# First stage of an encoder trunk: split products with the weights stationary against plain float32 with the token tiles stationary

## The diff under test

The split of x, of the down-projection weights and of the query projection's weights goes; these products are done in plain float32. For keys and values, a tile of 128 tokens is the stationary operand and the 288 columns of the weights move, so that tokens lie on partitions: the sum of squares comes from one ScalarE pass per tile, the power is one number per token, scaling and rotation are done per token on VectorE, and the 128x128 blocks are turned back by TensorE transposes. The latent is split into high and low parts when it is read from the turned banks. The down-projection of the queries stands behind the last tile. The query projection waits for its norm, loads its weights after the down-projection, and its results leave by ScalarE (plain lanes), VectorE (rotary lanes) and GpSimd (rounded copy). The own window of x is copied on the chip, where it was read by a second transfer. From the keys on the program is the same but for some waits.

Core of the diff (declarations, layouts and most removed lines are left out):

```diff
+        wkv_f, wq_f = region(74, ("wkv_f", [P, NK, KV_COLS], F32), ("wq_f", [P, NK, Q_RANK], F32))
+        [uq_f] = region(94, ("uq_f", [P, PAIRS, NQ * 2 * P], F32))
...
+        x01 = raw[:, 0:2, :].rearrange("p s n -> p (s n)").rearrange("p (k n) -> p k n", k=NK)
+        KV_BANKS = 3
+        def x_tile(t, k):
+            if t < 2:
+                return x01[:, k, tok[t]]
+            return raw[:, t, tok[k]]
+        def kv_bank(t):
+            return bank[t % KV_BANKS]
+        def kv_turns(t):
+            return bank[3 + t % 2]
...
+            with nc.allow_non_contiguous_dma(reason="eight positions a partition"):
+                sp.dma_start(pos_i[:], positions).then_inc(pos_in, 16)
+            sp.dma_start(cols[:], cols_in).then_inc(cols_arrived, 16)
+            ks = [slice(0, NK // 2), slice(NK // 2, NK)]
+            for h in range(2):
+                sp.dma_start(wkv_f[:, ks[h], :], wkv[h]).then_inc(wkv_in[h], 16)
+                load(h)
+            for item in range(2, TILE_ITEMS):
                 load(item)
+            for h in range(2):
+                sp.dma_start(wq_f[:, ks[h], :], wq[h]).then_inc(wq_in[h], 16)
+            sp.wait_ge(cq_ps, 1)
+            for i in range(PAIRS):
+                sp.dma_start(uq_f[:, i, :], uq[i]).then_inc(uq_in[i], 16)
+                if i == 3:
+                    load(UKV_ITEM[0])
...
-            for k in range(NK):
-                wait_lo(pe, X_ITEM[k])
-                wait_lo(pe, WD_ITEM[k])
-                ends = dict(start=k == 0, stop=k == NK - 1)
-                for h in range(2):
-                    x = (x_hi[:, k, halves[h]], x_lo[:, k, halves[h]])
-                    for m in range(NKV):
-                        s = slice(Q_RANK + P * m, Q_RANK + P * (m + 1))
-                        ins = product(bank[3 * h + m][:], (wd_hi[:, k, s], wd_lo[:, k, s]), x, **ends)
-                        if k == NK - 1:
...
+            def key_tile(t):
+                if t >= KV_BANKS:
+                    pe.wait_ge(kv_scaled, t - KV_BANKS + 1)
+                for k in range(NK):
+                    if t == 0 and k % (NK // 2) == 0:
+                        pe.wait_ge(wkv_in[k // (NK // 2)], 16)
+                        wait_raw(pe, k // (NK // 2))
+                    elif t >= 2 and k == 0:
+                        wait_raw(pe, t)
+                    ins = mm(kv_bank(t)[:, 0:KV_COLS], x_tile(t, k), wkv_f[:, k, :], start=k == 0, stop=k == NK - 1)
+                ins.then_inc(ckv_ps, 1)
+            def turn_tile(t):
+                pe.wait_ge(kv_scaled, t + 1)
+                if t >= 2:
+                    pe.wait_ge(ckv_lo_done, t - 1)
+                for m in range(NKV):
+                    ins = nc.tensor.transpose(kv_turns(t)[:, tok[m]], kv_s[:, t % 2, tok[m]], ident[:])
+                if t % 4 == 3:
+                    pe.wait_ge(rope_done, t + 1)
+                    ins = nc.tensor.transpose(kv_turns(t)[:, tok[NKV]], rot[:, t - 3:t + 1, :].rearrange("p t d -> p (t d)"),
+                                              ident[:])
+                ins.then_inc(kv_turned, 1)
+            def query_down():
+                for m in range(NQ):
+                    for k in range(NK):
+                        if m == 0 and k % (NK // 2) == 0:
+                            pe.wait_ge(wq_in[k // (NK // 2)], 16)
+                        ins = mm(bank[6][:, WIN * m:WIN * (m + 1)], wq_f[:, k, tok[m]], x01[:, k, wide],
+                                 start=k == 0, stop=k == NK - 1)
+                ins.then_inc(cq_ps, 1)
...
             def queries(i):
+                pe.wait_ge(uq_in[i], 16)
+                if i == 0:
+                    pe.wait_ge(cq_done, 1)
+                if i == 1:
+                    pe.wait_ge(kv_scaled, 6)
+                if i >= 2:
+                    pe.wait_ge(q_rot_done, i - 1)
+                    pe.wait_ge(qn_f_done, i - 1)
+                for part, dst in enumerate((plain_bank[i % 2], rope_bank[i % 2])):
                     for k in range(NQ):
+                        s = slice(WIDE * k + P * part, WIDE * k + P * (part + 1))
+                        ins = mm(dst[:, wide], uq_f[:, i, s], cq[:, k, :],
+                                 start=k == 0, stop=k == NQ - 1)
                 ins.then_inc(q_ps, 1)
+            key_tile(0)
+            pe.wait_ge(consts_made, 2)
+            turn_tables()
+            for t in range(1, NT):
+                key_tile(t)
+                turn_tile(t - 1)
+            query_down()
+            turn_tile(NT - 1)
+            pe.wait_ge(tab_done, 1)
+            pe.wait_ge(cq_squared, 1)
+            column_sums(R_Q, bank[7], lambda m, cs: cq_square[:, m, cs], NQ, WIN)
+            spread_roots(R_Q, bank[7], WIN)
             queries(0)
             queries(1)
...
+            act.wait_ge(ang_done, 1)
+            activate(absr[:], ang[:], ACT.Abs).then_inc(act_steps, 1)
+            activate(sines[:, :, 0:LANES], ang[:], ACT.Sin, scale=-1.0)
+            activate(sines[:, :, LANES:ROPE], ang[:], ACT.Sin)
+            act.wait_ge(act_steps, 1)
+            for d in range(2):
+                ins = activate(cosines[:, :, LANES * d:LANES * (d + 1)], absr[:], ACT.Sin,
+                               bias=cols[:, C_HALF_PI:C_HALF_PI + 1], scale=-1.0)
+            ins.then_inc(tables_done, 1)
+            def kv_squares(t):
+                act.wait_ge(ckv_ps, t + 1)
+                if t:
+                    act.wait_ge(kv_squared, t)
+                activate(junk[:], kv_bank(t)[:, 0:KV_RANK], ACT.Square, scale=1.0 / math.sqrt(KV_RANK),
+                         accum_out=kv_square[:, t:t + 1]).then_inc(kv_squared, 1)
+            def ckv_high(t):
+                act.wait_ge(kv_turned, t + 1)
+                for m in range(NKV):
+                    ins = activate(ckv_hi[:, m, tok[t]], kv_turns(t)[:, tok[m]], ACT.Copy,
+                                   scale=cols[:, C_GKV + m:C_GKV + m + 1])
+                if t % 4 == 3:
+                    for q in range(4):
+                        ins = copy(kr[NOPE:QK, tok[t - 3 + q]], kv_turns(t)[ROPE * q:ROPE * (q + 1), tok[NKV]])
+                ins.then_inc(ckv_hi_done, 1)
+            def rotary_keys(b):
+                for j in range(2):
+                    ins = copy(k_hi[NOPE:QK, b, j, :], kr[NOPE:QK, :])
+                ins.then_inc(kr_hi_done, 1)
+            def plain_queries(i):
+                act.wait_ge(q_ps, i + 1)
+                for j in range(2):
+                    ins = copy(qs_f[0:NOPE, 2 * i + j, :], plain_bank[i % 2][NOPE * j:NOPE * (j + 1), wide])
+                ins.then_inc(qn_f_done, 1)
+            kv_squares(0)
+            kv_squares(1)
+            ckv_high(0)
+            ckv_high(1)
+            kv_squares(2)
+            for t in range(3, NT):
+                kv_squares(t)
+                ckv_high(t - 1)
+            act.wait_ge(cq_ps, 1)
+            activate(cq_square[:], bank[6][:, 0:NQ * WIN].rearrange("p (m n) -> p m n", m=NQ), ACT.Square
+                     ).then_inc(cq_squared, 1)
+            ckv_high(NT - 1)
+            plain_queries(0)
+            plain_queries(1)
+            plain_queries(2)
+            high(UKV_ITEM[0] + 1)
+            act.wait_ge(ckv_hi_done, NT)
+            plain_queries(3)
+            rotary_keys(0)
+            for i in range(4, PAIRS):
+                plain_queries(i)
...
+            def scaled(t):
+                ps = kv_bank(t)
+                v.wait_ge(ckv_ps, t + 1)
+                v.wait_ge(kv_rooted, t + 1)
+                if t >= 2:
+                    v.wait_ge(rope_done, t - 1)
+                tt(rope_a[:, t % 2, :], ps[:, KV_RANK:KV_COLS], cosines[:, t, :], ALU.mult)
+                tt(rope_b[:, t % 2, 0:LANES], ps[:, KV_RANK + LANES:KV_COLS], sines[:, t, 0:LANES], ALU.mult)
+                tt(rope_b[:, t % 2, LANES:ROPE], ps[:, KV_RANK:KV_RANK + LANES], sines[:, t, LANES:ROPE], ALU.mult
+                   ).then_inc(rope_parts, 1)
+                if t >= 2:
+                    v.wait_ge(kv_turned, t - 1)
+                V.tensor_scalar(kv_s[:, t % 2, :], ps[:, 0:KV_RANK], kv_rstd[:, t:t + 1], None, ALU.mult).then_inc(kv_scaled, 1)
+                v.wait_ge(rope_parts, t + 1)
+                tt(rot[:, t, :], rope_a[:, t % 2, :], rope_b[:, t % 2, :], ALU.add).then_inc(rope_done, 1)
+            def ckv_low(t):
+                v.wait_ge(ckv_hi_done, t + 1)
                 for m in range(NKV):
+                    ins = stt(out=ckv_lo[:, m, tok[t]], in0=kv_turns(t)[:, tok[m]], scalar=cols[:, C_GKV + m:C_GKV + m + 1],
+                              in1=ckv_hi[:, m, tok[t]], op0=ALU.mult, op1=sub)
+                ins.then_inc(ckv_lo_done, 1)
...
+            scaled(0)
+            v.wait_ge(tab_ps, 1)
+            V.tensor_copy(tab[:], bank[7][:, WIDE:WIDE + WIN]).then_inc(tab_done, 1)
+            scaled(1)
+            ckv_low(0)
+            ckv_low(1)
+            scaled(2)
+            for t in range(3, NT):
```

(105 more changed lines are left out.)

249 lines of the change are left out of this document (68 added, 181 removed).

## The computation

```python
# layer 0: latent attention, then SwiGLU; layer 1: Conformer convolution, then SwiGLU
cq  = rms_norm(x @ w_dq, q_norm)            # 1024 -> 384
q   = (cq @ w_uq).reshape(S, 16, 64 + 32)   # 64 plain lanes, 32 rotary lanes
q_rope = apply_rope(q[..., 64:], cos, sin)
ckv_full = x @ w_dkv                        # 1024 -> 256 + 32
ckv = rms_norm(ckv_full[..., :256], kv_norm)
k_rope = apply_rope(ckv_full[..., 256:], cos, sin)
kv  = (ckv @ w_ukv).reshape(S, 16, 64 + 64) # k_nope, v
o   = softmax((q_nope @ k_nope.T + q_rope @ k_rope.T) * scale) @ v
x   = layer_norm(alpha * x + o @ w_o); x = layer_norm(alpha * x + swiglu(x)); ...
# apply_rope: [t1*cos - t2*sin, t2*cos + t1*sin]
```

## Where the time went without the edit

| what | before |
|---|---|
| median of 3 runs (lowest to highest) | 667.28 us (662.44 to 669.93) |
| the profiled execution: its time, its span | 663.43 us, 661.6 us |
| spans of the 8 cores in it | 643.3 to 661.6 us |
| granted TensorE clock over the span, by core | 0.868 to 0.905 |
| TensorE busy | 592.3 us, 90% of the span |
| VectorE, ScalarE, GpSimd busy | 302.9, 224.0, 124.5 us |
| moved by the DMA queues | 101.56 MB |

### One profiled run, no edit

The page is one execution under the profiler, slowest core; times in us unless marked ns, Lnnn a source line. Parts: engine busy times, 40 slices in busy tenths (PEclk is TensorE's granted clock), DMA queues, the critical chain, the costliest instruction groups (busy, mean ns, idle before and its releaser), DMA issues.

```text
span 661.6 us, 9699 instructions; the slowest of 8 cores (643.3 to 661.6 us)
## 1 busy us (share of the span) xinstructions
PE 592.3 (90%) x3998; PEld 537.5 (81%) x3998; DVE 302.9 (46%) x533; ACT 224.0 (34%) x408; POOL 124.5 (19%) x127
## 2 busy tenths in 40 slices
PE   3899778488999998979999999988999798999995
PEld 2688668367888877969999999988999787888884
DVE  2933489635666663120000000024433546787793
ACT  3464123734343332020000010004333625586670
POOL 2522255013445334045000000002000102000000
PEclk9897555699999999969999999997888676888998
DMA  7560125002020002987788877853433371999800
GB/s 200 198 197 1 48 87 167 32 8 96 1 75 21 2 0 79 322 300 202 248 245 239 249 251 234 243 191 105 151 129 129 107 211 53 309 348 345 281 0 33
DMA packets 29788, 101.56 MB, mean 153 GB/s; under 512 B 3248, under 2 KB 4656, under 8 KB 29744
## 3 DMA queue, kind: packets, MB, share of 16 engines
q1 hardware_dynamic: 29456, 99.88, 48.0%
q0 software_dynamic: 288, 1.05, 0.4%
HBM read 100.40 MB, written 0.52 MB: 153 GB/s over the span
## 4 chain that ended last, share of the span: by engine, by line
PE 75%; DVE 9%; ACT 6%; issue 4%; POOL 3%; DMA 1%; SPq 1%; DVEq 0%; ACTq 0%; POOLq 0%
PE bank L716 21%; PE st_ps L698 13%; PE bank L666 5%; PE bank L668 5%; PE bank L667 5%; PE bank L435 3%; PE bank L437 3%; PE bank L436 3%; PE st_ps L598 3%; PE st_ps L741 2%; PE bank L686 2%; DVE spread L1133 2%; ACT k_hi L943 2%; PE bank L574 2%; DMA raw<-xT 1%
## 5 line engine op out<-in xcount | busy, mean ns | idle before, releaser
L716 PE MATMUL bank<-act,raw 128*128 128x158 f32 x960 | 141.0, 312 | 2.0 <-ACT act L1002 2.0
L716 PEld LDWEIGHTS bank<-act,raw 128*128 128x128 f32 x960 | 139.6, 202 | 2.5 <-issue 2.5
L1103 DVE TENSOR_TENSOR low<-raw,high_ring 128x1024 fp32r<-128x1024 f32 x66 | 76.1, 1219 | 1.9 <-ACT high_ring L870 1.9
L870 ACT CAST high_ring<-raw 128x1024 fp32r<-128x1024 f32 x66 | 63.9, 1053 | 0.0
L1402 POOL TENSOR_TENSOR rstd<-var,minus_half 128x1 f32<-128x1 f32 (+2 forms) x9 | 5.9, 670 | 284.1 <-DVE var L1124 284.1
L1296 DVE TENSOR_TENSOR hid<-bank,gate_s 128x158 f32<-128x158 f32 x22 | 7.1, 323 | 89.6 <-PE bank L716 89.6
L1224 DVE TENSOR_REDUCE tile_max<-bank 128x1 f32<-128x512 f32 (+1 forms) x64 | 42.7, 683 | 10.6 <-PE bank L574 9.2
L698 PE MATMUL st_ps<-hid,raw 128*128 128x158 f32 x352 | 47.4, 297 | 0.0
L698 PEld LDWEIGHTS st_ps<-hid,raw 128*128 128x128 f32 x352 | 47.3, 190 | 0.0
L598 PE MATMUL st_ps<-qs_f,k_f 98*128 98x158 f32 x256 | 41.4, 301 | 4.3 <-ACT p_f L967 3.6
L598 PEld LDWEIGHTS st_ps<-qs_f,k_f 98*128 98x128 f32 x256 | 37.8, 190 | 8.4 <-ACT p_f L967 6.1
(11 more groups left out here) (215 smaller groups left out, 1148.8 us busy)
## 6 DMA issues: line engine op xcount, KB each, us to landing
raw<-chunks SPq DMA_DIRECT2D x164, 512.0 KB, 5.5
raw<-xT SPq DMA_DIRECT2D x8, 512.0 KB, 5.3
raw<-uq SPq DMA_DIRECT2D x8, 384.0 KB, 6.4
raw<-wd SPq DMA_DIRECT2D x8, 352.0 KB, 6.3
raw<-ukv SPq DMA_DIRECT2D x4, 512.0 KB, 3.2
gb<-rows_in POOLq DMA_DIRECT2D x2, 512.0 KB, 4.4
x_own<-xT SPq DMA_DIRECT2D x1, 632.0 KB, 6.2
out_rows<-res SPq DMA_DIRECT2D x2, 256.0 KB, 2.2
```

The costliest lines, as they stand in the source:

```text
L716: ins = mm(wide_bank(g, part)[:, wide], weights[:, tok[k]], (act_1, act_2)[n][:, k, :], start=k == 0, stop=k == NK - 1)
L870: ins = copy(h, r)
L1103: ins = tt(l, r, h, sub)
```

## Forecast, written ahead of the run

No engine was taken to bound the first 115.6 us throughout; TensorE waited for splits, then VectorE and GpSimd. The new stages summed to keys at 91 us, some 25 earlier: 667.3 - 25 = 642 us, range 629 to 656.

## On the chip

New time over old: 0.949, so faster.

The changed kernel takes 632.07 us (median of 4 runs, lowest 631.37) against 666.16 us before (4 runs, lowest 662.44): a ratio of 0.949, 95% interval 0.940 to 0.958. One of the four runs after, of 661.71 us, had two cores at a lower granted clock than the rest (0.83 against 0.87) and is left out of the ratio. The profiled execution took 631.96 us, its span is 629.9 us on core 6.

What follows compares the result with a forecast made beforehand.

Steps and rivals of the forecast that it cites:

- TensorE's own work doesn't shrink: Stretch before the keys' first product: only splits and most VectorE work leave the path, TensorE's products cost no less.
- no longer wait for split slices: First 30 us: TensorE, busy for 15.4 us and otherwise waiting for split slices, is freed of the splits.
- The term of the tiles: Keys' and values' down-projection: eight tiles of eight products, 288 columns at about 0.57 us each, 36 us.
- the transposes: Turning the token tiles back on TensorE: about 3 us.
- the rotary tables: Waits on the rotary tables in the first stage: 3 us.
- the start: Kernel start, until both halves of the first weights and tiles are in: about 15 us.
- the queries' down-projection: Down-projection of the queries: 24 plain products at 0.31 us, 7.5 us.
- the norm: Norm ahead of the query projection: about 7 us, serial over five engines, without GpSimd's splits beside it.
- the query projection: Projection of the queries: 48 plain products, 15 us, or 25 at half clock; 20 us taken.
- GpSimd beside VectorE: Before the keys: two diagonals alone took 8.4 us while GpSimd was splitting weights and latents; those splits go.
- little of it should be given back: Behind the keys' start: nearly all of some 25 us stays, as transfers are mostly idle before and weights gain time.
- The way to the slower side: First stage at half clock: tiles 61 us, keys at 127, kernel about 678; slower by over 1%: chance 0.03.

Runs made afterwards that it cites:

- all plain: Kernel before with down-projections and query projection both in plain float32, old order and orientation: 631.85 us against 650.11, ratio 0.977, on the third chip.

## Looking back

### Why the prediction was right, and where it was not

The prediction was 642 us, 25 us less than before, between 629 and 656; measured were 632.07 us, 34 us less. The time falls into the range, but its sum met it through two errors of opposite sign, and that is luck. The keys started 39 us earlier, not 25, and the scores that follow them 46 us earlier; then attention, for which the prediction gave nothing back, took 19 us longer than before. The rest of the kernel took 5 us less, so that 32 us are left in the spans of the two slowest cores.

**The main cause.** On the three chips that grant TensorE a clock of 0.81 at times, the gain is that of the token tiles and the order that they allow, not of the unsplitting. The end of attention there, in us:

| | query projection split | query projection plain |
|---|---|---|
| old order and orientation | 263.4 (before) | 261.9 (down-projections still split), 264.2 (all plain) |
| token tiles, norm and rotation per token | 234.1 and 234.1 | 236.8 (after), 234.2 and 234.5 |

On the same chip the tiles end attention 27 to 30 us earlier (263.4 and 236.8, 261.9 and 234.2, 264.2 and 234.5), and along a row it is at most 3 us. All of the lower row has its down-projections in plain float32 too; tiles with split products were not tried. Against the all-plain kernel in the old order (down-projections end at 62.6 us, keys start at 97.3, guard pass at 109.8), the changed kernel on the same chip has 51.6, 75.0 and 80.7: 11 us from the down-projections, 11 us from norm and query projection, 7 us between the keys and the guard pass, 29 us in all.

**The down-projections: 10 us, and they need the tiles.** The prediction said that TensorE's own work doesn't shrink and that it would no longer wait for split slices. The second is so: the products run without a gap from 14 to 52.5 us. The first is not so for the queries: their projection took 144 float32r products, 30 us of TensorE, and takes 48 plain ones in 17.4 us. But with the down-projections in plain float32 in the old orientation they ended at 62.9 us, against 62.8 split, and the kernel took 0.9986 of the time: a product of 512 columns costs 0.86 us, and 48 of them 41 us. With the tokens stationary the 288 columns of the weights move, without the padding of the rotary block: 64 products of 288 columns, a quarter fewer columns, in 31 us. The wait that unsplitting removes is paid in products unless the columns go down too.

**The term of the tiles was too large.** It took 0.57 us for a product of 288 columns, scaled from a mean of 312 ns for 158 columns. That mean is not the time of a product. It is the time of one record, of which a product leaves two that overlap: the row has 960 records for 480 products and 141.0 us, 0.29 us a product, with stretches at a lower clock in it. That 0.312 came near it is luck; the same column of the profile says 631 ns for products of 512 columns that take 0.86 us. Measured were 0.485 us for 288 columns and 0.27 us for 158. With the transposes (2 x 0.11 us a tile) and those of the rotary tables (0.3 us in all, no wait, against 3), tiles and all took 32.0 us where the prediction had 42; a part of the first tile was done before these 32 us began. The other terms were 14.1 us against 15 for the start, 6.5 against 7.5 for the queries' down-projection, 6.4 against 7 for the norm, 17.4 against 20 for the query projection. The keys start at 76.3 us, not 91.

**GpSimd beside VectorE was read rightly.** The prediction put the 8.4 us of two diagonals, small matrices that VectorE forms for the queries' norm, down to GpSimd's splitting at the same time. They took 8.4 us while GpSimd subtracted weights and latents, 4.8 us with the weights' subtractions gone but the latents' left, and 0.4 us in the changed kernel. The Trainium skill, "SBUF — State Buffer", section "SBUF: two separate sides", calls the port pair that VectorE and GpSimd share an exclusive lock held for a whole instruction; the traces agree: the 8.4 us stand beside four subtractions in a row (1.79 us, two in 4.68 us, 1.79 us), the 4.8 us beside two in 4.62 us.

**What the prediction left out:** from the keys to the guard pass it took 12.4 us before and 5.7 after. TensorE waited 6.9 us there for ScalarE, which rounded rotary keys and queries and copied constant rows first (3.9 us each for the keys and the rows); in the changed kernel the constant rows are written at the start, and the wait is 2.2 us.

**The step that failed was "little of it should be given back".** It looked for a collision of transfers, and none came. TensorE's clock gave it back: from 66 to 228 us the changed kernel was granted 0.81 (and 0.50 in short stretches between), where the kernel before had 1.00 from 135 to 286 us. From the guard pass, the first scores, to the end of attention both kernels do the same 900 records of products; it took 154.7 us instead of 135.4. On these three chips the level goes with the plain query projection. The changed kernel with that projection split again ran it at half clock, had 1.00 in attention, and ended attention at 234.1 us, where the changed kernel has 234.2; the kernel before with nothing but that projection plain started its keys 19 us earlier, was granted 0.81, and ended attention at 261.9 us against 263.4. Core by core it is the same: all 24 cores of three profiled executions of the changed kernel stand at 0.81 from 70 us at the latest to about 230, all 16 cores of two executions of the old order with a plain query projection from 102 us at the latest to about 250, and none of the 24 cores of the kernel before and of the tiles with a split query projection before 430 us. Nearly 50 us of rest ahead of the keys didn't bring the full clock back: it returned at 231 us, and at 228 to 230 without the rest. The Trainium skill, "TensorE: Matmul & The Clock Gate", section "Part 1: The HAM clock gate", names a third level of 13/16 of the full clock, which a current limit sets for a whole die. The level in the rows agrees, 0.81; that it is held "while the load lasts" doesn't, since it outlasted the rest, and neither does the whole die: in the profiled execution of the kernel before, cores 4 and 5 stood at it until 618 us and cores 6 and 7 of the same die never did.

**What stays open.** One of four chips was granted 0.81 nowhere in its profiled executions, and on it the all-plain kernel in the old order was 2.3% faster than the kernel before: there the unsplitting is worth something by itself. The changed kernel was not run there; if it too were granted 1.00 in attention, its attention would end some 17 us earlier, an estimate from the 153.8 us that it takes at 0.81 and the 136.8 us at 1.00 with the query projection split. Why the level comes on with the plain query projection, while the plain tiles before it ran at 1.00 from 15 to 55 us, no run here tells. Nor were the tiles tried without the new place of norm and rotation, so the 11 us of norm and query projection and the 7 us ahead of the guard pass are read from the traces, not undone one by one.

**The way to the slower side**, plain float32 at half clock throughout, didn't come: the tiles had 1.00. Its figures, 61, 13 and 25 us, are 1.7 times those at full clock, not the twice that it names.

### What to carry to other kernels

Before unsplitting float32 products, count moved columns: for 512 of them three float32r passes took 3 x 0.21 us here and one plain product 0.86 us, so the waits that go must be worth a third of the products, unless another orientation moves fewer columns, as the 288 of the tiles did. For 158 columns it is the other way round: 3 x 0.11 us against 0.27 at full clock. Count the products of the program before taking a mean out of the profile's rows, as a plain float32 product stands there as two records. Put norms and rotations where tokens lie on partitions, so that they come off the queue that feeds the projections. When a stage gets shorter, compare the granted clock of the stages behind it and not only their work: here a stage made 15 to 19 us faster by its arithmetic was worth nothing one stage later, on the chips that grant 0.81.

### What the runs showed of the hardware

- The granted clock has a level of 0.81 besides 0.50 and 1.00, in which TensorE left 192 instead of 223 records of products of attention in 30 us. On core 4 of the kernel before it stood from 456 to 618 us (0.50 in short stretches between), in the changed kernel on core 6 from 66 to 228 and again from 494 to 626, and with 48 us of rest inside the first stretch from 65 to 231.
- Pairs of cores (0 and 1, 2 and 3, 4 and 5, 6 and 7) have it nearly together and the rest of their die need not. In the profiled execution of the kernel before, cores 4 and 5 had it and span 661.6 and 659.6 us; cores 6 and 7 had none and span 643.3 and 647.6. With the tiles and a split query projection a core without it spans 611.8 us, and cores with one stretch, late in the kernel, 627.6 and 630.6.
- It is not on every chip: the same all-plain kernel had it in attention on one (guard pass to end 154.4 us) and not on another (140.9 us).
- Small float32r products follow the clock: of 158 columns, one started every 0.11 us at 1.00 and every 0.21 us at 0.50, and the weight loads beside them were busy all the time at either. In the query projection 144 of them took 30 us at half clock; the 48 plain products that replace them took 17.4 us at a clock that was mostly above half.
